# Scan of the bidirectional RWKV-7 mixer: grams and token-major copies made by one product per stationary operand

**Profiler page.** One profiled execution on the slowest core, in us unless ns is written; L12 is line 12 of the kernel. 1 busy time (PEld: TensorE's weight loads), 2 busy tenths in 40 slices (PEclk: granted clock), 3 DMA queues, 4 the chain that ended last, 5 costly groups with the idle time before them and its releaser, 6 DMA issues. The chain is left out here.

```text
span 2533.4 us, 62972 instructions
## 1 busy us (share of the span) xinstructions
PE 2421.2 (96%) x27732; PEld 2028.8 (80%) x27732; DVE 1151.0 (45%) x2492; ACT 725.0 (29%) x1812; POOL 793.3 (31%) x623
## 2 busy tenths in 40 slices
PE   7999999999998899999999799999999999999997
PEld 6885688888886788878788578888888888888886
DVE  3107820001334566666766554564444444444445
ACT  5117731011112455546455432211100011100014
POOL 3222122222331333333343272043332243232234
PEclk9999999999999899999999999999999999999998
DMA  6201021121111000000000063211110111111114
GB/s 170 54 26 40 10 88 72 71 75 55 34 42 51 3 4 4 4 4 4 4 4 4 3 258 108 92 56 37 42 34 34 51 34 42 39 37 34 34 67 150
DMA packets 39870, 124.92 MB, mean 49 GB/s; under 512 B 11568, under 2 KB 11568, under 8 KB 38448
## 3 DMA queue, kind: packets, MB, share of 16 engines
q1 hardware_dynamic: 39600, 120.90, 14.1%
HBM read 96.24 MB, written 20.97 MB: 46 GB/s over the span
## 5 line engine op out<-in xcount | busy, mean ns | idle before, releaser
L2198 DVE TENSOR_TENSOR ff_f<-ff_f,ff_ps 128x512 f32<-128x512 f32 x300 | 205.7, 686 | 173.4 <-PE ff_ps L98 173.4
L2106 ACT ACTIVATE ff_rl<-ff_ps 128x512 f32<-128x512 f32 (+1 forms) x96 | 50.5, 526 | 748.0 <-PE ff_ps L98 748.0
L2229 DVE TENSOR_TENSOR ff_sq<-ff_rl 128x512 f32<-128x512 f32 (+1 forms) x96 | 124.7, 1299 | 267.3 <-ACT ff_rl L2106 266.9
L1058 DVE TENSOR_TENSOR sc_q<-sc_ps,sc_cs 128x128 f32<-128x128 f32 x400 | 98.4, 281 | 195.3 <-PE sc_ps L465 193.7
L1973 POOL TENSOR_TENSOR ff_wd0h<-ff_wdr,params 128x1024 fp32r<-128x1024 f32 x16 | 30.3, 1893 | 459.0 <-DMA ff_wdr<-in_w_down 343.4
L815 ACT ACTIVATE sc_xy<-sc_ps 128x256 f32<-128x256 f32 x320 | 116.5, 386 | 174.2 <-PE sc_ps L481 171.5
L481 PE MATMUL sc_ps<-sc_xy,sc_q 64*64 64x64 f32 x3200 | 149.6, 220 | 7.0 <-DVE sc_q L1058 6.3
L98 PE MATMUL ff_ps<-hh,ff_wu1h 128*128 128x512 f32 (+1 forms) x384 | 136.0, 354 | 0.0
L98 PE MATMUL ff_ps<-hl,ff_wu1h 128*128 128x512 f32 (+1 forms) x384 | 136.0, 354 | 0.0
L98 PE MATMUL ff_ps<-hh,ff_wu1l 128*128 128x512 f32 (+1 forms) x384 | 135.8, 354 | 0.0
L98 PE MATMUL ff_ps<-hh,ff_wu0l 128*128 128x512 f32 (+1 forms) x384 | 135.8, 354 | 0.0
(11 more groups left out here) (327 smaller groups left out, 6851.2 us busy)
## 6 DMA issues: line engine op xcount, KB each, us to landing
ff_wur<-in_w_up SPq DMA_DIRECT2D x32, 512.0 KB, 3.4
ff_wdr<-in_w_down SPq DMA_DIRECT2D x32, 512.0 KB, 4.3
gwr<-in_w_in SPq DMA_DIRECT2D x31, 512.0 KB, 3.5
gm_dram<-gp_gm SPq DMA_DIRECT2D x8, 1280.0 KB, 4.5
ff_m<-gm_dram SPq DMA_DIRECT2D x16, 640.0 KB, 7.7
fr_x<-in_x SPq DMA_DIRECT2D x10, 512.0 KB, 5.0
ff_xs<-in_x SPq DMA_DIRECT2D x10, 512.0 KB, 4.5
x_dram<-ff_xo SPq DMA_DIRECT2D x10, 512.0 KB, 2.9
```

The source lines that it names most:

```text
L1058: nc.vector.tensor_tensor(Q1[g][:, :, :], q_out[g], joins[:, l, :].rearrange("p (u t) -> p u t", u=2), ALU.mult).then_inc(q_ready, 1)
L2106: nc.scalar.activation(rl[v % 2][:, 0:tn], ps[:, b, 0:tn], ACT.Relu).then_inc(relu, 1)
L2198: nc.vector.tensor_tensor(own, own, ps[:, 4 + v % 4, :], ALU.add).then_inc(added, 1)
L2229: nc.vector.tensor_tensor(sq[v % 2][:, 0:tn], rl[v % 2][:, 0:tn], rl[v % 2][:, 0:tn], ALU.mult).then_inc(squared, 1)
```

**Timings so far.**

- time, median of 3 runs: 2533.57 us (2532.5 to 2535.0)
- time of the profiled execution: 2535.28 us
- its span: 2533.4 us
- TensorE busy (PE), all of the span: 2421.2 us, 96%
- its weight loads (PEld): 2028.8 us, 80%
- VectorE busy (DVE): 1151.0 us, 45%
- ScalarE busy (ACT): 725.0 us, 29%
- GpSimd busy (POOL): 793.3 us, 31%

**Task.**

```python
def rwkv7_scan(r, w, k, v, a, bb):
    def step(S, inp):
        r_t, w_t, k_t, v_t, a_t, b_t = inp
        sa = jnp.einsum('zdhij,zdhj->zdhi', S, a_t)
        S = S * w_t[..., None, :] + sa[..., :, None] * b_t[..., None, :] + v_t[..., :, None] * k_t[..., None, :]
        y = jnp.einsum('zdhij,zdhj->zdhi', S, r_t)
        return S, y
    ...
    _, y = lax.scan(step, S0, xs)

# in rwkv7_mixer: 8 heads of 64 channels, 1280 tokens, two directions
y = rwkv7_scan(both(r_h), both(decay.reshape(b, L, N_DIR, H, N)), both(k_dir),
               both(v_h), both(-kk), both(kk * iclr_h))
y = y[:, :, 0] + jnp.flip(y[:, :, 1], axis=1)
```

**Modification.** The arrays move into buffers in which a plane of 64x64 unit matrices lies beside a and r: (a, r, eye) for even blocks, (eye, a, r) for odd ones. One product with 192 moving columns per stationary operand (b, then k) then gives the two grams and the token copy together, in place of one with 128 columns and one with 64. Results of b fill the gram bank and those of k the token bank, v's copies lie in the last 128 columns of the token bank. `arrays_by_token` stands where `gram_products` stood for the first chunk of a pair, and behind level 3's `level_xy` for the second; `by_token` is gone from between `level_q` and `level_xy` of levels 2 and 4. `begin` masks both grams of b, `mask` both of k. `token_copy` waits for `masked` and moves in ScalarE's order behind `level_copy` of level 2, and behind that of level 4 and `flip_copy`. TensorE's waits for `masked` and `tok_ready` of the first chunk move from the two sides of `side(t, 2)` to just behind `level_q` of level 3, ahead of the side pieces and `outputs`. The flips write another bank, so that the state product waits for their copy. The sign of b's token copy moves into the masks and `u_copy`.

```diff
@@ -153,7 +153,14 @@
         rk_ones = sb("sc_rk", [P, CT, P])
         norms = [sb(f"sc_n{n}", [P, 512]) for n in range(2)]
 
-        AR = [sb(f"sc_ar{n}", [P, 4, 2, BT]) for n in range(2)]
+        planes = sb("sc_planes", [P, 5, 2, BT])
+        BK = [sb(f"sc_bk{n}", [P, 2, 2, BT]) for n in range(2)]
+        EYE_AT = 2
+        A_AT = (0, EYE_AT + 1)
+        AR = [[planes[:, A_AT[j] + n, :, :] for n in range(2)] + [BK[j][:, n, :, :] for n in range(2)]
+              for j in range(2)]
+        moving = [planes[:, 0:3, :, :], planes[:, EYE_AT:EYE_AT + 3, :, :]]
+        a_at, eye_col = (0, C), (2 * C, 0)
         edge = [sb(f"sc_edge{n}", [P, GR, 2]) for n in range(2)]
         lw, cum, neg, icl, fac = (sb(f"sc_{n}", [P, 2, BT]) for n in ("lw", "cum", "neg", "icl", "fac"))
         by_chunk = lambda ap: ap.rearrange("p (n t) -> p n t", t=C)
...
@@ -184,11 +191,15 @@
         y_out = [side_by_side(b, 512 - 4 * C) for b in level_bank]
         yx_out = [two_banks(b)[:, 512 - 4 * C:512 + 2 * C].rearrange("p (n t) -> p n t", n=2)[:, :, 0:2 * C]
                   for b in level_bank]
-        flips_out = ps[:, GRAM_BANK, 0:HALF * C].rearrange("p (g t) -> p g t", g=HALF)
-        flip_out = [ps[:, GRAM_BANK, g % HALF * C:(g % HALF + 1) * C] for g in range(GR)]
+        flips_out = ps[:, U_BANK, 4 * C:6 * C].rearrange("p (g t) -> p g t", g=HALF)
+        flip_out = [flips_out[:, g % HALF, :] for g in range(GR)]
         p_out, u_out = apart(P_BANK, 0), apart(P_BANK, C)
         o_out, s_out = units(P_BANK, 2 * C, C), units(U_BANK, 2 * C, C)
-        gram_out, tok_out = units(GRAM_BANK, 0, 4 * C), units(TOK_BANK, 0, 3 * C)
+        pair_out = ps[:, GRAM_BANK:TOK_BANK + 1, :]
+        by_way = pair_out[:, :, 0:6 * C].rearrange("p m (u t) -> p u m t", u=2)
+        gram_of = lambda j, m: by_way[:, :, m, a_at[j]:a_at[j] + 2 * C].rearrange("p u (n t) -> p u n t", t=C)
+        tokens_of = lambda j: by_way[:, :, :, eye_col[j]:eye_col[j] + C]
+        v_out = pair_out[:, 1, 6 * C:8 * C].rearrange("p (u t) -> p u t", u=2)
         lora_out = lambda n, u: ps[:, TOK_BANK if u else GRAM_BANK, n * BT:(n + 1) * BT]
 
         cs_in, lora_in, scaled = sem("cs_in"), [sem(f"lora_in{c}") for c in range(CT)], sem("scaled")
...
@@ -410,43 +421,31 @@
                                                 start=True, stop=True)
                 last.then_inc(z_ps, 1)
 
-            def gram_products(q, g):
-                n = q * GR + g
+            def arrays_by_token(q, g):
+                ct, i = divmod(q, NB)
+                n, j = q * GR + g, q % 2
                 pe.wait_ge(arr_ready, q + 1)
                 if n:
                     pe.wait_ge(masked, n)
-                x = AR[q % 2]
-                for u in range(2):
-                    for m, lhs in enumerate((2, 3)):
+                    pe.wait_ge(tok_ready, n)
+                for m, done in enumerate((gram, gram_k)):
+                    if m == 1 and first_use(i, g):
+                        for u in range(2):
+                            for rows in heads:
+                                nc.tensor.matmul(v_out[rows, u, :], sT[rows, ct + 2 * CT, tokens(i, u, g)],
+                                                 eye[rows, :], start=True, stop=True)
+                    for u in range(2):
                         for rows in heads:
                             last = nc.tensor.matmul(
-                                gram_out[rows, u, m * 2 * C:(m + 1) * 2 * C], x[rows, lhs, u, chunk(u, g)],
-                                x[rows, 0:2, u, chunk(u, g)], start=True, stop=True)
-                last.then_inc(gram, 1)
-
-            def by_token(q, g):
-                ct, i = divmod(q, NB)
-                n = q * GR + g
-                if n:
-                    pe.wait_ge(tok_ready, n)
-                x = AR[q % 2]
-                for u in range(2):
-                    for rows in heads:
-                        nc.tensor.matmul(tok_out[rows, u, 0:C], x[rows, 2, u, chunk(u, g)],
-                                         neg_eye[rows, :], start=True, stop=True)
-                    for rows in heads:
-                        last = nc.tensor.matmul(tok_out[rows, u, C:2 * C], x[rows, 3, u, chunk(u, g)],
-                                                eye[rows, :], start=True, stop=True)
-                    if first_use(i, g):
-                        for rows in heads:
-                            last = nc.tensor.matmul(tok_out[rows, u, 2 * C:3 * C],
-                                                    sT[rows, ct + 2 * CT, tokens(i, u, g)],
-                                                    eye[rows, :], start=True, stop=True)
-                last.then_inc(tok_ps, 1)
+                                by_way[rows, u, m, :], BK[j][rows, m, u, chunk(u, g)],
+                                moving[j][rows, :, u, chunk(u, g)], start=True, stop=True)
+                    last.then_inc(done, 1)
 
             def flip(q, g):
                 pe.wait_ge(x1_ready, q * GR + g + 1)
-                pe.wait_ge(masked, q * GR + g // HALF * HALF + HALF)
+                done = (q * 2 + g // HALF - 1) * HALF
+                if done > 0:
+                    pe.wait_ge(s_ready, done)
                 for rows in heads:
                     last = nc.tensor.matmul(flip_out[g][across(rows, 1), :], XY[g][rows, X_AT, 1, :], eye[rows, :],
                                             start=True, stop=True)
...
@@ -646,6 +645,7 @@
                     level_q(q, 0, ga)
                     level_q(q, 0, gb)
                 if inner:
+                    pe.wait_ge(flipped, min(t + 1, PAIRS))
                     state_in(qs, sa)
                 if levels:
                     level_xy(q, 0, ga)
...
@@ -653,6 +653,7 @@
                 if inner:
                     solved(qs, sa)
                 if levels:
+                    pe.wait_ge(masked, q * GR + gb + 1)
                     pe.wait_ge(tok_ready, q * GR + gb + 1)
                 side(t, 0)
                 if ahead:
...
@@ -666,18 +667,16 @@
                 if levels:
                     level_xy(q, 1, ga)
                     level_xy(q, 1, gb)
+                side(t, 1)
                 if ahead:
                     pe.wait_ge(ta_ready, q + 3)
                 if more:
-                    gram_products(qa, sa)
+                    arrays_by_token(qa, sa)
                 if inner:
                     state_in(qs, sb_)
                 if levels:
                     level_q(q, 2, ga)
                     level_q(q, 2, gb)
-                side(t, 1)
-                if more:
-                    by_token(qa, sa)
                 if inner:
                     solved(qs, sb_)
                 if levels:
...
@@ -685,29 +684,26 @@
                     level_xy(q, 2, gb)
                 if inner:
                     state_out(qs, sb_)
-                if more:
-                    pe.wait_ge(masked, qa * GR + sa + 1)
-                side(t, 2)
-                if more:
-                    pe.wait_ge(tok_ready, qa * GR + sa + 1)
-                side(t, 5)
                 if levels:
                     level_q(q, 3, ga)
                     level_q(q, 3, gb)
+                if more:
+                    pe.wait_ge(masked, qa * GR + sa + 1)
+                    pe.wait_ge(tok_ready, qa * GR + sa + 1)
+                side(t, 2)
+                side(t, 5)
                 if inner:
                     outputs(qs, sb_)
-                side(t, 3)
-                if more:
-                    gram_products(qa, sb_)
                 if levels:
                     level_xy(q, 3, ga)
                     level_xy(q, 3, gb)
+                side(t, 3)
+                side(t, 4)
+                if more:
+                    arrays_by_token(qa, sb_)
                 if levels:
                     level_q(q, 4, ga)
                     level_q(q, 4, gb)
-                side(t, 4)
-                if more:
-                    by_token(qa, sb_)
                 if levels:
                     level_xy(q, 4, ga)
                     level_xy(q, 4, gb)
...
@@ -788,12 +784,12 @@
 
             def token_copy(q, g):
                 n = q * GR + g
-                act.wait_ge(tok_ps, n + 1)
+                act.wait_ge(gram_k, n + 1)
+                act.wait_ge(masked, n + 1)
                 if first_use(q % NB, g):
                     lo, hi = slot(q, 0, g), slot(q, 1, g)
-                    nc.scalar.activation(VT[:, lo:hi + 1:hi - lo, :], tok_out[:, :, 2 * C:3 * C], ACT.Copy)
-                nc.scalar.activation(TK[g][:, :, :, :].rearrange("p u n t -> p u (n t)"), tok_out[:, :, 0:2 * C],
-                                     ACT.Copy).then_inc(tok_ready, 1)
+                    nc.scalar.activation(VT[:, lo:hi + 1:hi - lo, :], v_out, ACT.Copy)
+                nc.scalar.activation(TK[g][:, :, :, :], tokens_of(q % 2), ACT.Copy).then_inc(tok_ready, 1)
 
             def keep(q, g):
                 i, n = q % NB, q * GR + g
```

(53 more changed lines are left out.)

**Effect.** The edit cost 1.3% of the run time.

The changed kernel takes 2566.18 us (median, 2565.17 to 2572.3) against 2534.17 us: 32 us more, ratio 1.0129, 95% interval 1.0117 to 1.0141. The forecast was 2551 us, slower by 0.7%.

A forecast was written before the change was run, and what follows sets the result against it. The prediction took TensorE to bound the scan. Waits of 0.6 us a step, partly hidden, less 0.1 to 0.2 saved, gave 0.5 us times 39 steps, 19 us: 2551 us, slower by 0.7%, range 2528 to 2568.

The forecast's parts named there:

- The bound: In the scan TensorE is the bound: busy 94.48 of 100 us, against 60.92 of VectorE and 57.62 of ScalarE.
- The joined product's saving: In the scan, cheaper streaming by joined products: 0.05 to 0.1 us less per chunk, 4 to 8 us over 80 chunks.
- The first chunk: Behind level 3's first product, TensorE stalls about 0.6 us a step for mask and token copy, against 0.1 before.
- the second chunk's term: At level 4's join, TensorE waits some 0.6 us where two waits of 0.4 in all stood: 0.2 more a step.
- where another wait already held TensorE: In scan steps with another wait already holding TensorE, the first chunk's stall of about 0.6 us is less; no size given.
- The strongest way to the other side: Slack in the scan's steps absorbs waits for mask and copy, cheaper streaming shows: 2527 us; faster by over 0.2% given 0.2.

**Why the prediction had the direction right and half the size.**

**The main cause.** The kernel is 32 us slower (2566.18 against 2534.17 us) because the token products, which stood between the two products of levels 2 and 4 and filled TensorE's wait for VectorE there, were taken out and put in front of those gaps. The kernel before with nothing but the first chunk's token products moved ahead of level 2 took 2553.46 us against 2534.24. With both chunks' token products moved beside their grams it took 2573.95 us against 2533.99, though some 10 us of that are waits for pieces of the norms and gates that this order brings. Neither has a joined product. In the changed kernel PE was busy 12.6 us less in the 39 steps of the scan and idle 48.3 us more. By the medians the 32 us divide like this:

- Splitting the joined product in two again, in its place, raised the time by 8 us (2574.36 against 2566.18). So joining gives 7 to 8 us, and all the rest of the change costs some 40.
- The first chunk's part, its token products moved and the copies (of both chunks) held behind the masks, in the kernel before and with two products: 2552.7 us, 18.5 us.
- The rest, 2574.36 less 2552.7, is 21.7 us (20.6 if each is taken against its own run of the kernel before). It is the second chunk's part, together with the planes, the two-bank results and the flips in another bank, which no run took apart.

The traces of the last two kernels say where that rest lies. The stretches that hold the first chunk's products and its masks and copy are the same in both, 5.13 us, and 2.25 and 2.26 us, though one of them has the planes and the two-bank results: these cost nothing there. Between the second outputs and level 4's second product the split kernel takes 4.58 us a step and the other 4.01. Its level 4 waits 36.1 us for the join in 39 waits, the other's, with the second chunk's token products still in their gap, 4.6 us in 6:

```profile
PE sc_ps L481 <- DVE sc_q L1057: 4.6, 6, 2.0
```

So the rest goes with the second chunk's place, by where the time lies; no run changed that place alone.

**The bound.** That TensorE bounds the scan was right; it also meant that any new wait of it would go into the time in full.

**The joined product's saving.** The forecast put it at 4 to 8 us, from the starts of products of 64 and of 128 columns. Measured: 7 to 8 us. In the timeline of the changed kernel four products of 192 columns, two pairs, start within 0.66 us (1160.41 to 1161.07), so 0.33 us a pair, against 0.32 forecast.

**The first chunk.** The forecast said 0.5 us a step: TensorE comes to its wait for mask and copy at 2.15 us behind level 2's first product, and these are ready at 2.8, a wait of 0.6 us where 0.1 stood. In one plain step of the changed kernel, level 2's first product was issued by about 1235.9 and the outputs started at 1238.78, 2.9 us later, after 0.66 us of waiting; the same step before had waited 0.35 us for its mask, not 0.1. Over all steps the stretch that ends there grew by 0.50 us in the mean. A wait that the forecast had in no term is that of the solve for ScalarE's copy of its right side: 9.7 us in 37 steps, where before had 4.0 us in 6. The whole of the first chunk costs 18.5 us over 39 steps, 0.47 us each. The account was right in size, though not in its reason. It blamed the held copy; the kernel before with the copy held, and TensorE's wait for it put behind level 3's first product, but with the filler in place, took 2530.85 us against 2533.99. With the filler gone, that pair of edits made no difference either (2552.7 us with it, 2553.46 without). Inside the changed kernel the copy's place does count: put between the two masks, in both chunks, it gave 12 us back (2554.49 us). All of this fits a held copy whose cost is about what level 3's first product, put ahead of the wait, saves; no run tried the two apart.

The Trainium skill, in "PSUM — Partial Sum Buffer", section "PSUM bank collisions raise a hardware error", says that ScalarE and VectorE may not access one bank in the same partitions at the same time, reads included. The changed kernel has k's grams and tokens in one bank, so that by this rule mask and copy must take turns. No run here shows what happens otherwise.

**The step that failed: the second chunk's term.** The forecast gave 0.2 us a step for it: TensorE would wait 0.6 us for level 4's join where two waits of 0.4 us in all stood. Measured: the wait is 0.95 us on average, where before the waits listed for it came to 6.1 us in all, 0.16 us a step, and the part costs some 21 us, 0.53 to 0.56 us a step, by the difference above. The wait was taken too short after the change and too long before it. Two more things were missing.

- The products no longer stand ahead of level 3's second product. In five steps, of both kernels, VectorE's halving of the learning rates takes about 3 us, and there TensorE waits with nothing to do: 2.06 us in one of them, where it had waited 1.39. All waits of level_xy's first line for a join together grew from 3.8 to 7.0 us.
- The granted clock, below.

The forecast also took something off for steps "where another wait already held TensorE". There was no such discount: 0.82 us a step by the parts above (0.47 and 0.56 less 0.21 for the joining) against 0.5 forecast. The forecast's own sum is also loose: 0.5 for the first chunk and 0.2 for the second were written as 0.6 together. The strongest way to the other side, that slack would absorb the waits, would have needed slack on TensorE, and 540.69 of 579.20 us busy leaves little.

**What stays open.** How the 21 us divide was not settled by a run. Putting the second chunk's products back ahead of level 3's second product shortened a plain step by 0.44 us and nearly removed level 4's wait for its join (37.0 to 5.1 us), but some steps with a side piece became longer, two of them at a granted clock of 0.90 and 0.70, and the kernel took 2569.07 us.

**What to carry to other kernels.**

Before two products with one stationary operand are joined, look at what each did where it stood: in a chain of product, mask, product, copy, a small independent product between two links may be worth more as filler than as work saved. Here joining saved 8 us, and the rest of the change, the lost places in the main, cost 40. Count the waits that such a move creates, but do not take a wait's total as the gain of removing it: with the second chunk's products put back ahead of level 3's second product, 37 us of waits for one join nearly vanished, and the time stayed (2569.07 us).

**What the runs showed of the hardware.**

**A wait can cost twice, by the clock.** In a step of the changed kernel, TensorE, busy for 1.78 of 4.40 us, waited 2.06 us for a join and was then granted less clock. The windows before and behind the end of that wait (start and end, length, busy time of PE, PEld, DVE, ACT and POOL; then granted clock, DMA share, GB/s):

```profile
1268.00:1272.40 4.40, 1.78 (x58) 1.49 (x54) 4.37 (x7) 0.85 (x3) 2.88 (x1) 0.96 0.00 0
1272.40:1275.90 3.50, 3.41 (x52) 2.95 (x54) 1.31 (x7) 0.77 (x2) 0.00 (x0) 0.57 0.02 5
```

```profile
1272.49 0.49 PE L476 MATMUL sc_ps<-sc_q,sc_xy 64*64 64x64 f32 x8 [2.06 <-DVE sc_q L1055]
...
1273.83 2.10 PE L439 MATMUL sc_ps<-sc_planes,sc_bk 64*64 64x192 f32 x14
```

A mean of 0.57 of full speed means that most of the stretch ran at the lower level, 1.2 GHz instead of 2.4, and the same 14 records of the joined product took 2.10 us instead of 1.31. The step was 18.42 us long against 15.59 before. In the same step of the kernel before, with a wait of 1.39 us, the clock stayed at 1.00:

```profile
1245.00:1252.00 7.00, 4.85 (x139) 4.09 (x140) 6.67 (x16) 1.46 (x5) 2.67 (x1) 1.00 0.01 2
```

```profile
1248.62 0.34 PE L477 MATMUL sc_ps<-sc_q,sc_xy 64*64 64x64 f32 x8 [1.39 <-DVE sc_q L1058]
```

Between 900 and 1400 us every window of 50 us of the kernel before has a granted clock of 1.00; of the changed kernel's ten, two have 0.97 and one 0.93. That is 50 us times 0.13, at most 6.5 us of full-speed work in that part of the profiled execution, which with 2572.3 us was also the slowest of four. The Trainium skill, in "TensorE: Matmul & The Clock Gate", part 1, says that the low clock is the default and that activity releases it; the trace agrees, with 0.57 behind the idle stretch.

**Why that wait was so long.** VectorE's halving, 0.41 us in one step, took 3.01 us in this one, and ended just behind an operation of GpSimd:

```profile
1268.83 3.01 DVE L932 TENSOR_SCALAR sc_icl<-sc_icl 128x512 f32<-128x512 f32 x1
```

```profile
1268.67 2.88 POOL L377 TENSOR_TENSOR sc_y<-sc_y,sc_bv 128x1280 f32<-128x1280 f32 x1 [7.10 <-DVE sc_xy L964]
```

GpSimd's addition ran from 1268.67 to 1271.55, the halving from 1268.83 to 1271.84. All ten halvings of about 3 us, five in the trace of each kernel, started 0.15 to 0.3 us behind the start of an operation of GpSimd and ended 0.28 or 0.29 us behind its end. In the step where it took 0.41 us (from 1238.08) GpSimd ran nothing. The Trainium skill, in "SBUF — State Buffer", section "SBUF: two separate sides", says that GpSimd and some operations of VectorE share a pair of ports under an exclusive lock and that the loser is blocked for the other's whole instruction; these two lines agree with it. No run here took GpSimd's operation away.
